# U rows' dense products: 768 tokens divided 512 and 256 instead of 384 and 384

## The edit

The two parts of the 768 tokens become 0 to 512 and 512 to 768. The matmuls, the gelu and the store of a part take the width of that part. Their counts are unchanged. In the gate stage the eight chunks of part 0 and the eight of part 1 are dealt to the four groups as 3; 3; 2 and 2; 6, where it was 4; 4; 4; 4. The gelu of part 0 stands in the fourth group in place of the third.

```diff
+PARTS = [slice(0, HALF), slice(HALF, TD)]
...
-        self.ge = ctx.enter_context(nc.sbuf_tensor("age" + self.tag, [P, 2, HW], F32))
+        self.ge = ctx.enter_context(nc.sbuf_tensor("age" + self.tag, [P, TD], F32))
...
-            eng.dma_start(self.ahead[bass.ds(a, 1)].rearrange("o e t -> (o e) t")[:, h * HW:(h + 1) * HW],
-                          self.ge[:, h]).then_inc(self.ge_out[h].sem, 16)
+            eng.dma_start(self.ahead[bass.ds(a, 1)].rearrange("o e t -> (o e) t")[:, PARTS[h]],
+                          self.ge[:, PARTS[h]]).then_inc(self.ge_out[h].sem, 16)
...
-        hs = slice(h * HW, (h + 1) * HW)
+        hs = PARTS[h]
         for k in chunks:
-            last = three_pass(pe, self.pa[h][:, 0:HW], self.uhi[:, p, k], self.ulo[:, p, k], self.h2hi[:, k, hs], self.h2lo[:, k, hs], k, KD)
+            last = three_pass(pe, self.pa[h][:, 0:hs.stop - hs.start], self.uhi[:, p, k], self.ulo[:, p, k], self.h2hi[:, k, hs], self.h2lo[:, k, hs], k, KD)
...
-        act.activation(self.ge[:, h], self.pa[h][:, 0:HW], ACT.Gelu).then_inc(self.ge_done.sem, 1)
+        hs = PARTS[h]
+        act.activation(self.ge[:, hs], self.pa[h][:, 0:hs.stop - hs.start], ACT.Gelu).then_inc(self.ge_done.sem, 1)
...
-    CH = 2 * KD // PER
+    IN_GROUP = [[(0, 0, 3)], [(0, 3, 6)], [(0, 6, KD), (1, 0, 2)], [(1, 2, KD)]]
...
-                            if k == PER // 2:
+                            if k == PER - 1:
                                 A.gelu(act, r, 0)
...
-                            h, c = divmod(k * CH, KD)
-                            A.multiply(pe, b * ROWS_BLOCK + (ROW_GATE + j), j % 2, h, range(c, c + CH))
+                            for h, first, end in IN_GROUP[k]:
+                                A.multiply(pe, b * ROWS_BLOCK + (ROW_GATE + j), j % 2, h, range(first, end))
```

More of the change, by code:

```diff
@@ L41 @@
 TD = DT * P
-HW = TD // 2
 SLOTS = HEADS * TOPK
@@ L1666, in rows_phase @@
     PER = NG // ROWS_BLOCK
-    CH = 2 * KD // PER
+    IN_GROUP = [[(0, 0, 3)], [(0, 3, 6)], [(0, 6, KD), (1, 0, 2)], [(1, 2, KD)]]
+    assert len(IN_GROUP) == PER
     NB = TD // BT
```

## What the kernel has to compute

```
act = gelu(einsum('pd,phkd->phk', xb, u))      # u = expert_u[experts]
out = einsum('phk,phkd->pd', gate * act, v)    # v = expert_v[experts]
```

## The kernel as it stood

| | |
|---|---|
| median time | 3471.01 us |
| profiled execution | 3466.04 us, span 3464.2 us |
| TensorE busy over the span | 3329.4 us (96%) |
| VectorE, ScalarE, GpSimd busy | 71%, 34%, 23% |
| U-row matmuls (3 x 2048 of 384 columns) | 1125 to 2391 us of the span |
| gate stage's one-hot matmuls | 1554 to 2123 us of the span |
| granted TensorE clock, mean | 0.985 |

### Its profile

One profiled execution on the slowest core, in us unless ns is written; L12 is line 12 of the kernel. 1 busy time (PEld: TensorE's weight loads), 2 busy tenths in 40 slices (PEclk: granted clock), 3 DMA queues, 4 the chain that ended last, 5 costly groups with the idle time before them and its releaser, 6 DMA issues. The chain is left out here.

```text
span 3464.2 us, 53656 instructions
## 1 busy us (share of the span) xinstructions
PE 3329.4 (96%) x18867; PEld 3048.2 (88%) x18867; DVE 2470.2 (71%) x5027; ACT 1165.2 (34%) x2084; POOL 783.9 (23%) x901
## 2 busy tenths in 40 slices
PE   6997999899799999999999999999999999999998
PEld 5997999778688999999999999998788888888886
DVE  7435777454688768888888886513777777777777
ACT  3003666432322222236666654222222212222220
POOL 1000111011000023333333333401333333333331
PEclk9998999999899999999999999999999999999999
DMA  7622222243211256768888888755999989998996
GB/s 282 219 94 87 92 95 95 102 149 128 69 49 48 90 193 219 246 240 259 300 299 296 295 301 313 273 159 167 299 285 290 291 279 291 293 286 283 291 291 240
DMA packets 426021, 743.20 MB, mean 215 GB/s; under 512 B 224944, under 2 KB 276320, under 8 KB 416608
## 3 DMA queue, kind: packets, MB, share of 16 engines
q0 software_dynamic: 99200, 371.24, 31.8%
q1 hardware_dynamic: 318048, 316.89, 29.1%
q10 hardware_dynamic: 8576, 52.47, 3.8%
HBM read 607.30 MB, written 133.19 MB: 214 GB/s over the span
## 5 line engine op out<-in xcount | busy, mean ns | idle before, releaser
L494 PE MATMUL apab<-h2hi,auhib 128*128 128x384 f32 x2048 | 703.8, 344 | 16.8 <-DVEq L61 13.1
L495 PE MATMUL apab<-h2lo,auhib 128*128 128x384 f32 x2048 | 686.7, 335 | 0.0
L496 PE MATMUL apab<-h2hi,aulob 128*128 128x384 f32 x2048 | 686.5, 335 | 0.0
L1529 POOL DMA_INDIRECT nx<-in_expert_v,fw_now x256 | 311.3, 1216 | 698.5 <-DVE acc L1555 681.6
L494 PEld LDWEIGHTS apab<-h2hi,auhib 128*128 128x128 f32 x2048 | 386.9, 189 | 19.6 <-DVEq L61 15.8
L495 PEld LDWEIGHTS apab<-h2lo,auhib 128*128 128x128 f32 x2048 | 387.0, 189 | 0.0
L496 PEld LDWEIGHTS apab<-h2hi,aulob 128*128 128x128 f32 x2048 | 385.9, 188 | 0.0
L1555 DVE SCALAR_TENSOR_TENSOR acc<-nx,fw_share,acc 128x1024 f32<-128x1024 f32 x256 | 327.4, 1279 | 0.5 <-DVE raw L2408 0.5
L1611 DVE TENSOR_TENSOR aulob<-raw,auhib 128x1024 fp32r<-128x1024 f32 x128 | 156.7, 1224 | 215.5 <-ACT auhib L1607 215.0
L2471 PE MATMUL eheld<-vhi,Hhi 128*128 128x512 f32 x768 | 302.8, 394 | 6.2 <-SPq L2331 3.9
L2471 PE MATMUL evo<-vhi,Hhi 128*128 128x512 f32 x768 | 299.6, 390 | 3.9 <-DVEq L61 3.9
(11 more groups left out here) (333 smaller groups left out, 7240.1 us busy)
## 6 DMA issues: line engine op xcount, KB each, us to landing
raw<-in_expert_u POOLq DMA_DIRECT2D x128, 512.0 KB, 5.5
raw<-in_expert_v SPq DMA_DIRECT2D x124, 512.0 KB, 4.0
ahead_dram<-ageb SPq DMA_DIRECT2D x256, 192.0 KB, 4.6
gates_dram<-arena ACTq DMA_DIRECT2D x48, 1024.0 KB, 6.0
urow<-ahead_dram SPq DMA_DIRECT2D x128, 384.0 KB, 5.9
ijw<-gates_dram SPq DMA_DIRECT2D x96, 384.0 KB, 7.3
late<-in_w_ada SPq DMA_DIRECT2D x48, 512.0 KB, 7.3
left<-gates_dram SPq DMA_DIRECT2D x32, 384.0 KB, 8.1
```

Of the source, the lines that this page charges most:

```text
L494: pe.matmul(out, lhi, rhi, start=(k == 0), stop=False)
L495: pe.matmul(out, lhi, rlo, start=False, stop=False)
L496: return pe.matmul(out, llo, rhi, start=False, stop=(k == n - 1))
L1529: pool.indirect_dma_start(self.ring[i], None, table, bass.IndirectOffsetOnAxis(ap=self.now[:, h, i:i + 1], axis=0)).then_inc(self.row_in[i ...
```

## A guess before measuring

TensorE was taken to bound the kernel where the change acts. Cheaper matmul pairs in the U rows gave 8.5 us less, two thirds taken as 6 us, the rest neutral: 3465 us, between 3461 and 3472.

## Measured

The kernel needs nearly the same time, 0.24% more.

The changed kernel took 3480.17 us (median of 20 runs, 3473.19 to 3489.48) against 3471.93 us (20 runs) for the kernel before: a ratio of 1.0024 with a 95% interval of 1.0017 to 1.0032. It is slower by 8.2 us. The span of the profiled execution went from 3464.2 to 3472.5 us, also by 8.3 us.

What follows compares the result with a forecast made beforehand.

Steps and rivals of the forecast that it cites:

- a slower end: Whole kernel: slower by over 0.2%, chance 0.09; its strongest way was a later gelu delaying gate rows, ending near 3479 us.
- What bounds the stage: Middle of the gate stage: TensorE bounds it, busy 200.00 us of 200 at a granted clock of 1.00.
- The step that failed: U rows' 3072 matmul pairs: each falls from 346.7 to 343.9 ns, 8.5 us less in all, of which 6 us taken.
- The 256-column pitch of 117.2 ns: U rows' 256-column matmuls: 117.2 ns from start to start, from eighteen taking 2.11 us in another stage with other operands.
- the case that the prediction itself named as one of no gain: U rows: if 256-column matmuls took 120 ns, a fixed 13.3 ns over the columns, nothing would be gained.
- The 512-column pitch: U rows' 512-column matmuls: 226.7 ns from start to start, from six taking 1.36 us; about 2 ns or 5 us open.
- The rest, which it took to be neutral: Gate groups of 2.04 to 2.11 us against 2.08, the first part's later gelu, and unchanged store bytes and number: no change.
- The slower case that the prediction named: Gate stage: next row's first matmul waits 0.3 us for the later gelu in 48 rows, 14 us, ending near 3479 us.

## Looking back

### Why the prediction was wrong

The prediction was 3465 us, 6 us less than before, with a change within 0.2% as its likeliest case and a slower end at 9%. The kernel became 0.24% slower, 8.2 us (5.9 to 11.1).

**What bounds the stage: right.** TensorE is busy for 200.00 of 200 us in the middle of the gate stage before and after; what changed is what its matmuls cost.

**The main cause.** Matmuls of 512 columns are slower for a while after a break in the stream. Behind the first, which is delayed at any width, their starts after one-hot products are about 229, 233, 236, 224, 231, 236, 228, 233 and 231 ns apart before they settle at 226.7 ns: 41 ns lost. Matmuls of 384 columns lose 3 ns. In the gate stage every group of a row follows four one-hot products, three of four groups begin with 512-column matmuls, and none of these has more than nine of them, so they never settle. There a row inside a block of four costs 94 ns more, and widths and their dealing together cost 4.1 us in the stage. In the other two stages only the change from 256 to 512 columns once a row breaks the stream (233, 236, 228, 233, 231 ns): 20 ns a row, 1.6 us by this for 80 rows (1.3 us in the trace). With 384 and 384 put back in the gate stage alone, the stage fell from 575.5 to 570.0 us (1.4 of these 5.5 us are a fall of the clock that one profile had and the other did not) and the kernel to 1.0008 of the time before (0.9998 to 1.0019). With a small matmul put in as a break at four places of each row of the first stage, away from the one-hot products, nearly the same slow sequence came up, and 512 and 256 cost 3.3 us more than 384 and 384 there, where they had cost 1.0. This pair of runs shows the cause: breaks alone raised the cost of the widths from 20 to 73 ns a row.

**The step that failed.** The prediction priced 3072 pairs at a settled pitch: 346.7 ns for two of 384, 343.9 for 512 and 256, 8.5 us of gain, of which it took 6. Two things were wrong in it, and they turn 6 us of gain into 5.4 us of loss. The 256-column pitch of 117.2 ns was read over eighteen matmuls of another stage, whose pitch wanders between 115 and 122 ns; here it is 120.0, and a settled pair costs 346.7 ns, the case that the prediction itself named as one of no gain. And a settled pitch was put on groups of nine matmuls that start anew each time: they were to last 2.04 us and lasted 314 + 1850 ns, 2.16 us, of which some 84 ns are the first matmul's delay that was there before with 384 columns too; the rest, 37 ns a group, is new. The 512-column pitch was right where nothing breaks the stream. The trace of the kernel before had what was needed: its group of twelve began with 257 ns, and its matmuls of 512 columns in the expert stage showed single distances of 231, 235 and 236 ns beside the median of 227.

The Trainium skill, page "TensorE: Matmul & The Clock Gate", section "Back-to-back issue gap", gives the gap of an isolated matmul as its columns over 2.4 GHz and 2.5 ns more. The streams of this case, with a weight load for each matmul, do not run at that: 384 columns would be at 162.5 ns by it, and the trace has 173.3; the measurement decides.

**The rest, which it took to be neutral: wrong by 1.2 us.** The prediction checked the later gelu against the next row's use of its PSUM bank, where there is indeed no wait. It did not look at what stands behind the gelu in ScalarE's order: the one-hot row for the first group of the next block of four rows. With only the gelu moved, 384 and 384 kept, that row is ready later at each of 11 blocks: TensorE starts its products 0.10 us behind it, so it waits for it, where the row had lain ready for 0.47 us. A block's start takes 114 ns more; the profile shows 11 x 114 ns, while the kernel's time, 1.0006 of the time before (0.9996 to 1.0016), is too coarse for it. With 512 and 256 a block's start costs 74 ns net. The slower case that the prediction named, 0.3 us of wait in each of 48 rows before the first U matmul, did not come about: TensorE has no wait of this kind in the gate stage, before or after. That the kernel still ended near the 3479 us given for that case is chance: other causes add up to it.

**The sum.** 4.1 us for the widths in the gate stage, 1.3 us in the other stages and 1.2 us at block starts are 6.6 us, within the interval of 5.9 to 11.1. The two profiles differ by a further 1.4 us in the first gate group, where the granted clock fell behind 2.87 us of idleness in the kernel after and not in the kernel before. That fall was seen with 384 and with 512 columns, and its absence too, so it is not counted as the change's; whether it comes more often with one of them is open.

**What stays open** is why the 512-column matmuls are slow after a break, and after which breaks. The traces show that it needs no one-hot products, and that the 512-column matmuls of the expert stage run at a median of 227 ns with DMA at 0.90. They also show an exception. With 512 and 256 and the chunks dealt 4; 4; 4; 4, the second group of each row, twelve 512-column matmuls behind one-hot products and behind twelve more of 512, reads 233, 231 and then 227 ns behind its first: 12 ns lost and not 41. So width and break alone do not decide it; whether it is what came before the break was not tried.

### What to carry to other kernels

Before two equal parts are made unequal, read the pitch of each width in a stream with the same breaks as the new one will have, not in a long undisturbed one: the columns' sum was the same here, and 5.4 of the 6.6 us that are accounted for were lost behind restarts and changes of width. Widths are not interchangeable by their column count: after a break 384 columns settled after three matmuls, 512 mostly after ten, and 448 never did. And when work moves to a later slot of an engine, even of one that is a third idle, look at what stands right behind it in that engine's order, at the seams between blocks too.

### What the runs showed that was not expected

A stream of 448-column matmuls stayed at 202.7 ns each, in a fixed round of 199, 207, 203, 202 and 203 ns, where 320, 384 and 512 columns settle at 146.7, 173.3 and 226.7 ns, all 13.3 ns over their columns at 2.4 GHz. The slow start of the 512s repeats to the nanosecond or two from row to row at the same place of a row, though it is not the same at every place. And the first gate group behind the same 2.87 us of idle TensorE ran partly or wholly at 1.2 GHz in five of eight profiles (4.5 to 6.3 us long) and at 2.4 GHz in three (3.1 to 3.8 us).
